# Two transformer blocks with a mixture of experts: the order in which the experts' weights are loaded

### What is the reference?

```python
def hierarchical_moe(h, rg_w, rg_b, re_w, re_b, w_gate, w_up, w_down):
    ...                                   # top group of 4, top 2 experts in it -> combine (256 x 16)
    out = jnp.zeros_like(hf)
    for e in range(N_EXPERTS):
        act = jax.nn.silu(hf @ w_gate[e]) * (hf @ w_up[e])
        out = out + combine[:, e:e + 1] * (act @ w_down[e])
    return out.reshape(b, s, d)

def second_block(...):
        ...
        y = hierarchical_moe(h2, ...)
        x = x + gate2 * y
    return rmsnorm(x, final_g)
```

### What was edited?

In the loop over steps 2 to 5 the three groups of loads of a step are issued in another order, which is that of steps 0 and 1. No load, place or wait is added or removed.

```diff
                 with sp.Fori(1, PAIRS // 2 - 1) as two_pairs:
                     for odd in range(2):
-                        step(two_pairs * 2 + odd, odd, (gates_0, downs, gates_1))
+                        step(two_pairs * 2 + odd, odd, (gates_0, gates_1, downs))
                 load_some(r * PAIRS + PAIRS - 1, PAIRS - 1, 1, downs)
```

### Where does the old version spend its time?

The page is one execution under the profiler, slowest core; times in us unless marked ns, Lnnn a source line. Parts: engine busy times, 40 slices in busy tenths (PEclk is TensorE's granted clock), DMA queues, the critical chain, the costliest instruction groups (busy, mean ns, idle before and its releaser), DMA issues.

```text
span 725.7 us, 10217 instructions
## 1 busy us (share of the span) xinstructions
PE 698.7 (96%) x4002; PEld 481.4 (66%) x4002; DVE 397.5 (55%) x722; ACT 328.4 (45%) x540; POOL 2.6 (0%) x5
## 2 busy tenths in 40 slices
PE   5999999999999999999999999998999999999994
PEld 3999989767777776799977776864344343344342
DVE  5644744776856978644665668657233323323325
ACT  6543434554758466344457776432123222212214
POOL 1000000000000000000000000000000000000000
PEclk9999999999999999999999999999999999999999
DMA  9974666753645549865344435769999999999961
GB/s 354 419 275 187 213 251 249 289 229 134 232 135 213 175 179 356 310 260 229 116 142 173 149 116 215 293 267 428 419 431 417 429 426 429 421 428 425 419 251 58
DMA packets 20011, 202.18 MB, mean 279 GB/s; under 512 B 2434, under 2 KB 3458, under 8 KB 7428
## 3 DMA queue, kind: packets, MB, share of 16 engines
q1 hardware_dynamic: 19248, 200.61, 69.5%
q10 hardware_dynamic: 724, 1.05, 0.4%
HBM read 200.59 MB, written 1.05 MB: 278 GB/s over the span
## 4 chain that ended last, share of the span: by engine, by line
PE 52%; DVE 4%; DMA 3%; ACT 2%; issue 1%; ACTq 0%
PE psum L1239 13%; PE psum L1285 7%; PE psum L884 7%; PE psum L885 7%; PE psum L886 7%; DMA ring<-in_expert_w_down 3%; PE psum L1182 2%; PE psum L1202 2%; PE psum L1123 1%; DVE ring_rounded L1818 1%; PE psum L1138 1%; PE psum L1262 1%; PE psum L990 1%; ACT ring_rounded L1474 0%; PE psum L1120 0%
## 5 line engine op out<-in xcount | busy, mean ns | idle before, releaser
L1818 DVE TENSOR_TENSOR ring_rounded<-ring,ring_rounded 128x1024 fp32r<-128x1024 f32 (+1 forms) x131 | 153.7, 1214 | 61.3 <-ACT ring_rounded L1474 61.3
L1474 ACT ACTIVATE ring_rounded<-ring 128x1024 fp32r<-128x1024 f32 (+1 forms) x132 | 129.6, 1038 | 8.9 <-PE psum L886 8.9
L884 PE MATMUL psum<-hT_rounded,ring_rounded 128*128 128x256 f32 x360 | 102.8, 286 | 0.0
L885 PE MATMUL psum<-work_rounded,ring_rounded 128*128 128x256 f32 x360 | 101.8, 283 | 0.0
L886 PE MATMUL psum<-hT_rounded,ring_rounded 128*128 128x256 f32 x360 | 101.8, 283 | 0.0
L885 PE MATMUL psum<-ring_rounded,hT_rounded 128*128 128x512 f32 (+1 forms) x224 | 86.8, 387 | 0.0
L1239 PE MATMUL psum<-ring,work 128*64 128x512 f32 x320 | 83.8, 592 | 0.4 <-issue 0.4
L884 PE MATMUL psum<-ring_rounded,hT_rounded 128*128 128x512 f32 (+1 forms) x208 | 83.3, 401 | 0.0
L886 PE MATMUL psum<-ring_rounded,work_rounded 128*128 128x512 f32 (+1 forms) x208 | 80.2, 386 | 0.0
L884 PEld LDWEIGHTS psum<-hT_rounded,ring_rounded 128*128 128x128 f32 x360 | 69.0, 192 | 3.0 <-issue 2.5
L885 PEld LDWEIGHTS psum<-work_rounded,ring_rounded 128*128 128x128 f32 x360 | 69.0, 192 | 0.1
(11 more groups left out here) (296 smaller groups left out, 1057.1 us busy)
## 6 DMA issues: line engine op xcount, KB each, us to landing
ring<-in_chunks SPq DMA_DIRECT2D x44, 2048.0 KB, 8.3
ring<-in_expert_w_down SPq DMA_DIRECT2D x16, 2048.0 KB, 16.9
ring<-in_expert_w_gate SPq DMA_DIRECT2D x12, 2048.0 KB, 16.2
ring<-in_expert_w_up SPq DMA_DIRECT2D x8, 2048.0 KB, 19.0
gates<-in_expert_w_up SPq DMA_DIRECT2D x8, 1024.0 KB, 21.9
hT<-in_expert_w_gate SPq DMA_DIRECT2D x4, 1024.0 KB, 16.3
mixed<-in_expert_w_gate SPq DMA_DIRECT2D x4, 1024.0 KB, 19.7
ring<-in_chunks SPq DMA_DIRECT2D x4, 512.0 KB, 7.5
```

The lines of the kernel that those rows point to most:

```text
L884: nc.tensor.matmul(out, a[0], b[0], start=start, stop=False, skip_group_check=True)
L885: nc.tensor.matmul(out, a[0], b[1], start=False, stop=False, skip_group_check=True)
L1474: nc.scalar.activation(as_rounded(high_piece(c, q)), src[:, piece_of(c, q)], ACT.Copy).then_inc(chunk_hi, 1)
L1818: v.tensor_tensor(as_rounded(w[:, piece]), w[:, piece], was_rounded(high_piece(c, q)), ALU.subtract)\
```

### What were the times without the change?

| | |
|---|---|
| Time, median of 3 runs | 726.75 us (726.12 to 726.77) |
| Profiled execution, its own time | 727.52 us |
| Its span | 725.7 us |
| TensorE busy | 698.7 us (96% of the span) |
| Matmuls with gate and up weights (L1239 with `ring`) | x320, 83.8 us busy, 592 ns each |
| Matmuls with down weights (L1285) | x256, 57.8 us busy, 597 ns each |
| Loads of down weights | x16, 2048 KB each, 16.9 us from issue to landing (median) |
| Moved by DMA | 202.18 MB, 279 GB/s over the span |

### What happened to the run time?

The edit cost 1.5% of the run time.

The changed kernel takes 738.19 us (median of 4 runs, 736.63 to 738.61) against 726.70 us (median of 4 runs, 726.12 to 726.77): 1.0152 times as long, 95% interval 1.0141 to 1.0164. The forecast was 736.6 us, in a range of 732.5 to 739.0. The profiled execution took 737.78 us, its span is 736.0 us. TensorE is busy for 702.2 us (698.7 before), matmuls with down weights for 61.7 us (57.8 before) at a mean of 632 ns (597 before), and a load of down weights lands 20.1 us after its issue in the median (16.9 before).

A forecast was written before the change was run, and what follows sets the result against it. The prediction took the expert stage to be bound almost equally by TensorE and the one weight queue, both without idle time. Two loads put ahead gave 726.75 + 9.9 = 736.6 us, 8 times in 10 between 732.5 and 739.0.

The forecast's parts named there:

- The queue has no idle time to win back: Expert stage: the one weight queue already moves 405 to 440 GB/s in every slice from about 483 to 695 us.
- Two more loads go ahead of pair 6's second down, 9.9 us: Weight queue: 4.19 MB more ahead of pair 6's second down weight, 9.9 us at 425 GB/s, so it lands that much later.
- Shorter stalls in pairs 4 and 5, part of the 9.9 us and not added to it: Earlier pairs: stalls of the same kind, within the 9.9 us because the queue works on through them; pair 3 should just escape.
- It lands at 690.9 us and the matmuls start then: Pair 6's second down weight: lands at 680.96 + 9.9 = 690.9 us, and the matmuls that followed it at once start then.
- The way to the other side: Queue not strictly in issue order, or moving bytes faster: only the 1.2 us wait changes, about 725.5 us; faster 0.04, within 0.2% 0.05.

### Why was the prediction right, and what its sum left out?

**The main cause, stated outright.** In the kernel before, the experts' weights come over one queue that is busy from 483 to 695 us at 405 to 442 GB/s, and it needs more time for a pair's loads (29.6 us at 425 GB/s, an estimate) than TensorE for a pair's work (26.3 us). The change puts two loads of 2.1 MB, which pair 7 needs, ahead of the down weights that pair 6 needs sooner. Pair 6's second down weight landed 189.2 us after the expert stage began instead of 179.5. That is 9.7 of the 10.9 us by which pair 7, counted from there too, begins later. With the new order in step 5 alone, the step that loads gate and up of pair 7 and the downs of pair 6, the kernel took 737.44 us against 726.71, and that weight landed at 189.2 us too; with one of the two loads moved ahead instead of both 731.88, and it landed at 184.1; with the new order everywhere but some 2 of a pair's 12.6 MB left out 725.74. So the loss follows the bytes that stand ahead, and it needs a full queue.

**"The queue has no idle time to win back": right.** Issuing expert 1's loads as their places came free, at 649 instead of 660 us, moved no byte faster: the slices show 410 to 440 GB/s, 405 to 442 before. The Trainium skill, page "DMA: Bandwidth & Descriptors", section "Measured (HBM→SBUF, 128 partitions, SWDGE, issued from GpSimd)", has 425 GB/s for a transfer of 16 MB; the slices here, from another issuer, lie around the same rate.

**"Two more loads go ahead of pair 6's second down, 9.9 us": right.** The weight landed 9.7 us later. In the kernel with step 5 alone changed, TensorE stands still for 9.8 us before the first down matmul of pair 6, where it did not wait before (it waited 1.2 us before the second). With one load ahead instead of two, pair 6's first down weight was issued 10.7 us earlier and landed only 5.5 us earlier, about the time of one load: the place in the queue counted, not the moment of issue. The Trainium skill, page "DMA: Bandwidth & Descriptors", says in the section "Two DMAs through the same engine are not ordered" that within one queue of one DMA engine descriptors start in order; the trace agrees as far as landings show it.

**"Shorter stalls in pairs 4 and 5, part of the 9.9 us and not added to it": right.** They were 3.3 and 1.3 us, and pair 3 escaped, as forecast. With the new order in steps 2 to 4 alone, where these two pairs waited 3.5 and 0.2 us, the kernel took 731.54 us, 4.8 us more than before; with it in step 5 alone it lost 10.7 us; with all it lost 11.5, not 15.6. While TensorE stood still the queue worked on, so the wait in pair 6 shrank from 9.8 us to 3.8, and pair 6's second down landed 189.2 us into the stage with the earlier stalls and without them.

**"It lands at 690.9 us and the matmuls start then": right in the landing, not in the start.** It landed at 690.0 us, in a run that entered the expert stage 0.6 us earlier. But its matmuls did not start then: the first down's 16 were still running, at a granted clock of 0.50. The forecast had no term for the clock. By the rows: the first down's matmuls began at 685.18; at full clock they would have been through 3.65 us later, at 688.8, before that landing, and the second's 3.65 us after it, at 693.7. They ended at 694.89, so the clock gave about 1.2 us there (an estimate from these rows; no run kept the clock up). These 1.2 us and the 9.7 of the landing are the 10.9 by which pair 7 begins later. So the sum was not right by luck, it was short by one small term: 736.6 us forecast, 738.19 measured. The medians differ by 11.5 us; the 0.6 beyond 10.9 has no row in the two profiled executions.

**The ledger of the stage, by TensorE.** Pair 7 begins 10.3 us later than before in a run that entered the expert stage 0.6 us earlier (500.77 against 501.40): 10.9 us. TensorE waits 8.4 us for down weights instead of 1.2, which is 7.2; pair 4's down matmuls take 8.56 us instead of 7.09, which is 1.5; pair 6's take 9.70 instead of 7.30, which is 2.4. Together 11.0 by the unrounded rows, 0.1 more than found. The slow matmuls thus cost 3.9 us where they stand, but only about 1.2 us in the end: the rest ran while a later weight was still on its way.

**The way to the other side** (the queue not in order, or moving bytes faster, 725.5 us) did not come; that time came only where bytes were left out, at 725.74 us.

### What carries over to other kernels?

When a queue of loads is busy from end to end, order it by when the data is needed, not by when its place comes free: in these runs an earlier issue bought no bandwidth and pushed something else back by its own transfer time. Price such a change as bytes put ahead of the last load that is waited for, and do not add up the stalls of earlier steps, since the queue works on during each of them. Then add what TensorE's clock costs behind the last landing that is waited for (about 1.2 us here); what it costs before an earlier one is swallowed like the stall.

### What did the runs show of the hardware that was not expected?

- Waits of 3.3 and 3.8 us before the down matmuls were followed by matmuls at a granted clock of 0.50 (1.2 GHz instead of 2.4): the longest took 1116 ns instead of 592. After the wait of 1.3 us the 16 matmuls took their usual 3.65 us. The longer waits made the 32 matmuls behind them 1.5 us (pair 4) and 2.4 us (pair 6) longer; with the new order in steps 2 to 4 alone, after a wait of 3.5 us in pair 4, it was 2.6 us (9.64 instead of 7.09), and with one load moved ahead, after 4.7 us in pair 6, 1.7 us (8.78). What sets these sizes is not shown. The Trainium skill, page "TensorE: Matmul & The Clock Gate", section "HAM oscillation — how this bites in real kernels", describes a DMA wait that lets the engine start cold again; the rows here agree for the longer waits.
- A single issue on SyncE was held up for 10.0 us (at 646.36 us, with step 5 alone changed), on a full queue: a load issued just before it, at 645.88, landed 31.7 us later. With the same order and fewer bytes that issue took 0.40 us. The chain of waits shows SyncE as its step, but what held SyncE was the full queue: where only one load stood ahead, the down weight was issued 10.7 us sooner and just stood in the queue longer, 26.89 us instead of 21.74.
- Where TensorE's waiting falls made little difference: 8.4 us in three places and 9.8 us in one ended pair 6 at 694.89 and 695.39 us, 194.1 and 194.3 us after the stage began.
